# Moving the selection of the next experts one part later in a gathered expert mixer

**Trace summary.** The page is one execution under the profiler, slowest core; times in us unless marked ns, Lnnn a source line. Parts: engine busy times, 40 slices in busy tenths (PEclk is TensorE's granted clock), DMA queues, the critical chain, the costliest instruction groups (busy, mean ns, idle before and its releaser), DMA issues.

```text
span 1632.3 us, 19634 instructions
## 1 busy us (share of the span) xinstructions
PE 1362.4 (83%) x5086; PEld 907.7 (56%) x5086; DVE 1239.6 (76%) x3029; ACT 270.4 (17%) x667; POOL 651.0 (40%) x553
## 2 busy tenths in 40 slices
PE   0878888999766699899849989957999899899893
PEld 0444444688655566566526656635666565565561
DVE  5365763489789977888848788886778878878866
ACT  1313333211223311011000110111101101101101
POOL 0000000000010026666636665663666666666561
PEclk9999999999989999999969999988999999999997
DMA  9632431243252149999999999999999999999995
GB/s 365 229 109 85 160 150 52 78 143 117 106 197 71 66 156 410 403 410 410 402 369 380 409 396 411 408 367 385 410 410 403 404 411 408 392 405 407 410 409 205
DMA packets 140818, 486.25 MB, mean 298 GB/s; under 512 B 15072, under 2 KB 25056, under 8 KB 140384
## 3 DMA queue, kind: packets, MB, share of 16 engines
q0 software_dynamic: 73728, 268.47, 41.8%
q1 hardware_dynamic: 57328, 205.13, 32.9%
q10 hardware_dynamic: 9712, 12.06, 2.1%
HBM read 473.02 MB, written 12.58 MB: 298 GB/s over the span
## 4 chain that ended last, share of the span: by engine, by line
DMA 28%; DVE 22%; PE 22%; issue 17%; POOL 5%; DVEq 3%; ACT 1%; SPq 1%; POOLq 0%; ACTq 0%
DMA work<-in_down,staged 22%; PE mm L1371 7%; POOL work L576 5%; PE mm L1419 4%; DVE work L1234 4%; PE mm L1467 3%; DVE W L1225 3%; DVE W L1224 2%; DMA wring<-in_down_tiles 2%; PE mm L1514 2%; DMA work<-in_up,staged 2%; DVE x_sb L1248 1%; DVE W L1248 1%; PE mm L1377 1%; PE att_ps L1483 1%
## 5 line engine op out<-in xcount | busy, mean ns | idle before, releaser
L1514 PE MATMUL mm<-h2T,wring 128*128 128x256 f32 x2048 | 468.3, 382 | 47.2 <-DMA wring<-in_down_tiles 47.2
L1514 PEld LDWEIGHTS mm<-h2T,wring 128*128 128x128 f32 x2048 | 392.9, 192 | 156.5 <-issue 83.1
L576 POOL DMA_INDIRECT work<-in_up,staged x256 | 326.9, 1277 | 232.9 <-DVE x_sb L1248 160.9
L576 POOL DMA_INDIRECT work<-in_down,staged x256 | 294.1, 1149 | 293.3 <-DVE work L1234 209.5
L1234 DVE CUSTOM_DVE_ANT_0 work<-work,x_sb 128x1024 bf16<-128x1024 f32 x256 | 307.9, 1223 | 83.4 <-DMA work<-in_down,staged 81.9
L1525 PE MATMUL sc<-wring,work 128*128 128x512 f32 x256 | 140.2, 676 | 50.0 <-DVE work L1254 50.0
L1248 DVE SCALAR_TENSOR_TENSOR x_sb<-work,x_sb 128x1024 f32<-128x1024 f32 x128 | 164.1, 1282 | 19.6 <-DMA work<-in_up,staged 10.8
L1248 DVE SCALAR_TENSOR_TENSOR W<-work,W 128x1024 f32<-128x1024 f32 x128 | 163.9, 1281 | 18.4 <-DMA work<-in_up,staged 18.3
L1525 PE MATMUL sc<-h2T,work 128*128 128x512 f32 x256 | 122.7, 602 | 6.6 <-DVE work L1254 6.6
L1506 PE MATMUL tr<-W 128*128 128x128 f32 x512 | 82.6, 312 | 53.6 <-DVE W L1225 50.2
L804 ACT ACTIVATE work<-work 128x4 f32<-128x4 f32 x64 | 13.1, 205 | 637.2 <-DVE work L1234 637.2
(11 more groups left out here) (233 smaller groups left out, 1413.3 us busy)
## 6 DMA issues: line engine op xcount, KB each, us to landing
wring<-in_down_tiles SPq DMA_DIRECT2D x128, 512.0 KB, 8.7
wring<-in_up SPq DMA_DIRECT2D x64, 512.0 KB, 6.7
h2T<-in_up SPq DMA_DIRECT2D x64, 512.0 KB, 6.8
wring<-in_w_ada SPq DMA_DIRECT2D x48, 512.0 KB, 5.5
wring<-in_w_query SPq DMA_DIRECT2D x32, 512.0 KB, 3.4
gates_kept<-work ACTq DMA_DIRECT2D x32, 256.0 KB, 2.2
W<-gates_kept SPq DMA_DIRECT2D x2, 4096.0 KB, 15.3
W<-in_w_in SPq DMA_DIRECT2D x3, 2048.0 KB, 17.4
```

The source lines that it names most:

```text
L576: nc.gpsimd.indirect_dma_start(ring[:, r % RING], None, table, bass.IndirectOffsetOnAxis(ap=staged[:, side, r:r + 1], axis=0),).then_inc(a ...
L1514: last = T.matmul(mm[:, bank, 0:DT], tile_down[slot][:, k], h2T[:, 0, k], start=(k == 0), stop=(k == KD - 1))
```

**Starting point.**

- median of 3 runs: 1636.04 us (1634.09 to 1651.65)
- the profiled execution: 1634.09 us, span 1632.3 us
- PE busy: 1362.4 us (83%)
- DVE busy: 1239.6 us (76%)
- Pool busy: 651.0 us (40%)
- DMA: 298 GB/s over the span
- indirect DMA `in_up`: 256, mean 1277 ns on Pool
- indirect DMA `in_down`: 256, mean 1149 ns on Pool

**Computes.**

```python
q = (ht @ w_query).reshape(T, PEER_HEADS, 2, PEER_QDIM // 2)
sc = jnp.einsum('thpd,hpnd->thpn', q, sub_keys)
sub_s, sub_i = lax.top_k(sc, PEER_TOPK)
cand_s = sub_s[:, :, 0, :, None] + sub_s[:, :, 1, None, :]
cand_i = sub_i[:, :, 0, :, None] * PEER_N_KEYS + sub_i[:, :, 1, None, :]
top_s, top_j = lax.top_k(cand_s.reshape(...), PEER_TOPK)
experts = jnp.take_along_axis(cand_i.reshape(...), top_j, axis=-1)
gates = jax.nn.softmax(top_s, axis=-1)
u = jnp.take(expert_down, eb, axis=0)
a = gelu(jnp.einsum('tkd,td->tk', u, xb))
w = jnp.take(expert_up, eb, axis=0)
out = jnp.einsum('tk,tkd->td', gb * a, w)
```

**Patch.** The three selection steps stand after the dot products of parts 1, 2 and 3 instead of 0, 1 and 2, and Pool has one more wait before it copies a unit's expert numbers to the tile that the gathers read.

```diff
                     pool.wait_ge(index_ready, unit + 1)
+                    pool.wait_ge(up_free, unit * TOPK + 1)
                     nc.gpsimd.tensor_copy(staged[:, side], index[:, bass.ds(unit * TOPK, TOPK)]
                                           ).then_inc(staged_ready, 1)
...
                     dot_products(unit, q // 2, part)
-                    if more and part == 0:
+                    if more and part == 1:
                         V.tensor_copy(key_s.rearrange("p a n -> p (a n)"),
                                       scores[:, bass.ds((unit + 1) * (2 * P), 2 * P)])
                         dve.drain()
                         top_keys([key_s[:, p] for p in range(2)], of_one)
-                    if more and part == 1:
+                    if more and part == 2:
                         top_sums(best_v, True, of_one)
-                    if more and part == 2:
+                    if more and part == 3:
                         chosen_keys(of_one, [(sel[:], 0, 2)])
                         expert_numbers(unit + 1)
                     tile_weights(q, i, 2 * part + 1)
```

**Forecast.** The prediction took the DMA engines to set the pace where all gathers run. It added 22 us, the middle of 15 to 30 us lost over 15 unit boundaries, to 1636 us, giving 1658 us, range 1632 to 1700.

**Outcome.** The kernel now needs 2.7% more time.

The kernel with the change took 1682.52 us, median of 4 runs (1681.15 to 1687.9), beside 1640.12 us before, median of 4 (1634.09 to 1651.65). The ratio is 1.0267, 95% interval 1.0228 to 1.0305: 42.4 us more.

A forecast was written before the change was run, and what follows sets the result against it.

The forecast's parts named there:

- 22 us on a base of 1636 us: Whole kernel: 15 unit boundaries losing 1 to 2 us each, 15 to 30 us, middle 22, added to 1636 us.
- That DMA sets the pace there: Stretch where all gathers run: DMA engines set the pace, busy 1.02 at 409 GB/s; DVE busy 51.61 of 61 us.
- The 61 us that the prediction gave to a unit: Stretch of the gathers: one unit of 16 expert rows takes 61 us, with DVE busy 51.61 us of it.
- its sum: Unit boundaries: 1 to 2 us of lost DMA and DVE time at each of 15, 22 us in the middle.
- That the first gather goes out 7.3 us later: Unit boundary, Pool: the next unit's first gather goes out near 1038.9 instead of 1031.58 us, about 7.3 us late.
- That the queued work and the tile loads cover most of the gap, and only 1 to 2 us are lost per boundary: Unit boundary: about 9.1 us of queued work and tile loads hide part of the delay; 1 to 2 us lost.
- DVE needs the rows 3.6 us after the first gather goes out: Unit boundary, DVE: first gather goes out near 1038.9 us, and DVE needs rows again near 1042.5 us.
- the case for the other side: Unit boundaries: 9.1 us backlog covers all 7.3 us, time stays at 1636 us or slightly below; within 1% had chance 0.36.

**Why the prediction was too low.**

The kernel became slower by 42.4 us (1640.12 to 1682.52 us, ratio 1.0267, interval 1.0228 to 1.0305). The prediction said slower, at 1658 us, with a range up to 1700 us that held the time; it gave the growth as 22 us on a base of 1636 us, about half of what came, and 1658 us is only 18 us above the 1640.12 us measured beside the change.

The words used below: a unit is the work on one block and head, sixteen gathered rows of each table; its last part is the last four of them. At a unit boundary Pool copies the next unit's expert numbers and starts its gathers. Between Pool's gathers SyncE loads the tiles of the dense blocks.

**Main cause.** After the change Pool issues a unit's first gathers so late that the DMA queues run all but empty at nearly every unit boundary, in a stretch whose pace the DMA engines set. With DVE's moved order, but every unit gathering by the first unit's list (the other fifteen lists unused) so that Pool could issue early, the kernel took 1643.99 us; with the same order and list and both of Pool's waits kept, it took 1685.53 us. The late issue alone is 41.5 us. In the trace the throughput falls from 416 to 27 GB/s for 2 us at one boundary (the lowest 2 us have 52 GB/s in the mean of the fifteen boundaries, 352 GB/s before, and at 13 of them less than 70 GB/s), and fourteen units take 943.48 us instead of 906.42 us with the same bytes and the same busy time of DVE. DVE's wait for `in_down` rows grew from 72.3 to 107.7 us in them.

**That DMA sets the pace there:** right. The fourteen units ran at 400 GB/s with a DMA share of 1.01 before and at 384 GB/s with 0.97 after, and DVE's busy time stayed at 731 us. The 61 us that the prediction gave to a unit were those of one unit; the mean is 906.42 / 14 = 64.7 us, which its sum doesn't use.

**That the first gather goes out 7.3 us later:** nearly right. Measured from the end of the last dot product it went out 8.1 us after it in the unit looked at; before the change it went at that end. Most of the 0.8 us is Pool's start: from its small copy to the first gather it took 2.0 us instead of 1.3 us, as the copy itself took 1.08 us instead of 0.38 us.

**That the queued work and the tile loads cover most of the gap, and only 1 to 2 us are lost per boundary:** wrong in size, and this is the step that failed. A unit grew by 37.06 / 14 = 2.65 us, where the sum took 1.5 us. The time from issue to use of one gather, 9.1 us, was set against the lateness of 7.3 us. But the queues begin to drain at the last gather that was issued, not at the moment where the next one used to be. Before the change Pool was already silent for 3.3 us at this point (3.0 us in the mean of fifteen boundaries); after it the silence is 12.3 us, from 1259.45 to 1271.73 us (13.3 us in the mean), and the first rows need another 4.7 us to be used. The throughput held at 403 to 416 GB/s until 1269.73 us, 10.3 us after the last issue: the queued work, tile loads included, was about as long as the prediction took it to be, and the gap was longer. By the prediction's own numbers DVE needs the rows 3.6 us after the first gather goes out (1038.9 to 1042.5 us; measured 3.3 us), and that was set against no figure for how long a late gather takes: 4.7 us. The tile loads didn't fill in: SyncE issued none between 1266.54 and 1272.90 us, and what it waited for was a tile's last matmul on PE, which frees a slot, as its timeline (start, duration in us) and the list of waits from 1260 to 1282 us (in total, times, longest) show. That is SyncE's usual pace, two loads about every 6.9 us:

```profile
1266.54 0.33 SPq L520 DMA_DIRECT2D wring<-in_down_tiles  x1
1272.90 0.33 SPq L523 DMA_DIRECT2D h2T<-in_up  x1
```

```profile
SPq L523 <- PE sgu_ps L1526: 16.9, 3, 5.8
```

Fifteen boundaries of 2.65 us are 40 us, close to the 42.4 us of the medians.

**That the work already queued might hide the whole delay (the case for the other side):** it doesn't, as the fall to 27 GB/s shows. A part is hidden all the same, since 8.1 us of lateness cost 2.65 us. How much is hidden depends on what DVE has to do in the meantime: with DVE's order as before and Pool waiting for all four weighted rows, the kernel took 1719.02 us. The first gather went out 9.8 us after the last dot product instead of 8.1 us, DVE was ready for its rows 0.4 us after that issue instead of 3.3 us, and it waited 8.7 us for four rows instead of 5.0 us.

The price doesn't rise evenly with the silence. In the mean of the fifteen boundaries Pool was silent for 8.0 us with its new wait alone (12 us of time lost), 10.6 us with the moved selection alone (21 us), 13.3 us with both (42 us), and 14.1 us when it waited for all four weighted rows (77 us).

**The two halves of the change.** With Pool's new wait alone the kernel took 1654.49 us (ratio 1.0073), with the moved selection alone 1663.24 us (ratio 1.0125); these prices, 12 and 21 us with intervals of 5 and 7 us, add up to 33 us of the 42 us; whether the rest is an interaction isn't settled. The moved order without any lateness, by the first unit's list, costs about 4 us (ratio 1.0022, 1643.99 beside 1639.07 us). A kernel with the last two selection steps together in part 2 took 1655.73 us (ratio 1.0095) with no gather late at the boundary. Its trace has a hole in the throughput ahead of the unit's end that the changed kernel has not; that this hole is its cost is argued and not shown.

What stays open: where the 12 us of the new wait alone lie. Behind Pool's first copy its profiled execution took 9.7 us more, but the fourteen units only 3.5 us of that (909.91 us). The stages ahead of that copy, which no kernel here changes, ended between 447.2 and 460.1 us in the profiled executions, and one execution of each kernel can't separate a few microseconds.

**What to carry to other kernels.**

When transfers set the pace, what counts is the longest stretch in which their issuer is silent, measured from its last issue to the next transfer's first data, against the work queued at that last issue. Look at the issuer's timeline around the change, not only at how much one issue moves, and ask of every other stream that should fill the gap whether it has a free slot to load into. The result that names the next addresses should be ready before the issuer has sent the last transfers of the present round; work that is merely "one step later" on an engine with slack can empty the queues. And see what else the engine that uses the data has to do when the late transfers go out: 13.3 us of silence cost 42 us, and 14.1 us cost 77 us where DVE was ready for the rows almost at once.

**What the runs showed of the hardware.**

Pool's copy of 128x16 numbers took 0.20 us where DVE had no long instruction beside it and 1.08 us where DVE was in its weighted rows. The first is from the kernel with Pool waiting for all four weighted rows, here its group in the list of costly groups:

```profile
L587 POOL COPY staged<-W 128x16 uint32 x16 | 3.1, 196 | 298.0 <-DVE W L1249 173.1
```

In the changed kernel the sixteen copies took 1022 ns in the mean: the first, ahead of all weighted rows, 0.19 us, the other fifteen 1.08 us. The one at 1269.73 us ended at 1270.81 us, just past the start of DVE's next row at 1270.67 us. With Pool's new wait alone both kinds stand in one execution: 0.20 us at ten boundaries, at nine of which no weighted row was under way as the copy began (at the tenth one had begun 0.02 us before), and 1.08 to 1.28 us at the five where one was. The Trainium skill, SBUF — State Buffer, "SBUF: two separate sides", says that a DVE operation with two SBUF inputs and a GpSimd operation that reads SBUF exclude each other for a whole instruction; the weighted row has two such inputs, and the traces agree with this.
